# The order of the last gate-up tiles and down projections in a fused block's feed-forward

## The chip, the cores and the metric
One core of a Trainium2 chip runs the whole program in one launch. The metric is device time in microseconds (us), as the median of several runs; lower is better.

## The reference, cut to what matters
The reference runs a gated delta rule layer, a gated linear attention layer and then an attention block with a feed-forward, for 1024 tokens of width 1024 in float32. The change touches the last feed-forward and what follows it:

```python
hn = rms_norm(h, ffn_norm_g[l])
h = h + (jax.nn.silu(hn @ w_ffn_gate[l]) * (hn @ w_ffn_up[l])) @ w_ffn_down[l]
y = rms_norm(h, final_norm_g)
return y[:, PAD + N_META:]
```

`w_ffn_gate` and `w_ffn_up` are 1024 x 2816, `w_ffn_down` is 2816 x 1024.

## The kernel before, in words
**Products.** Each float32 factor is held as two rounded parts, high and low. A product is three matmuls: high by high, low by high, high by low (`passes`, L1187 to L1190). ScalarE copies the high part, VectorE subtracts it from the original for the low one.

**Units.** The feed-forward's 2816 inner columns are cut into 22 tiles of 128. A gate-up unit, gu j, computes tile j of both products, transposed (128 inner columns x 1024 tokens), in 96 matmuls of 128x512. A down unit, dn i, multiplies tiles 2i and 2i + 1 by their 256 rows of the down weights and adds to all of y: eight blocks n of 128 tokens, two halves of 512 columns each, six matmuls for each half, 96 in all. `unit_plan` (L49) writes out the order: gu 0, then for each i gu 2i+1, gu 2i+2, dn i. The last i has one gate-up tile less, so the end is dn 8, gu 19, gu 20, dn 9, gu 21, dn 10. That list has 33 entries; u is the place in it. The host lays the weights of the units out in this order too (L2911), and all five engines' programs walk through it: TensorE at L1220, ScalarE at L1749, VectorE at L2384, SyncE at L2809.

**Weights.** SyncE brings the 1 MB of unit u into `raw[u % 2]` (two rooms of 2048 columns in `arena`, at 13696 and 15744) once the parts of unit u - 2 are made (L2794, L2809). `split_unit(u)` makes the parts in `W[u % 3]`: ScalarE the high one (L1729), VectorE the low one (L2359). On both engines the split for u + 1 is called ahead of the work on a gate-up unit u, and at n == 2 inside a down unit u (L1756, L2387). Event ("wl", u) says that the parts of unit u are there.

**Activations.** When gu j is complete, ScalarE takes Silu of the gate bank pair (L1765, "sil"), VectorE multiplies by the up pair (L2406, "mul"), ScalarE copies the high part (L1767, "ah") and VectorE makes the low part (L2408, "al"). The parts of tile j lie in `AA[j % 3]`; its high part waits for the down unit that used the tile three before. dn i waits for ("al", 2i) and ("al", 2i + 1).

**Banks.** TensorE's results go to eight banks of 512 columns. gu j takes two pairs: banks 0 to 3 where j % 4 is 0 or 1 (j over 0), else 4 to 7. dn i takes the four others in turn: 4 to 7 where i is odd or for the last unit, else 0 to 3. VectorE empties each down result by adding it to y (L2393).

**The end.** With the last down unit runs the final RMS normalisation of y, block by block: Square with a sum on ScalarE (L1720), two small steps on GpSimd (L2642, L2438), scaled copy on ScalarE (L1722), product with the gain on VectorE (L2382), store by SyncE. It has two buffers, `sg`, so block n waits for the store of block n - 2.

Of the kernel before, what the change touches and what calls it, by code (L numbers as in the profile page):

```python
# [10 lines left out]
F32R = mybir.dt.float32r  # L11
I32 = mybir.dt.int32
ALU = mybir.AluOpType
ACT = mybir.ActivationFunctionType
# [11 lines left out]
FF_TILES = 22  # L26
# [22 lines left out]
def unit_plan():  # L49

    plan = [("gu", 0)]
    for i in range(FF_TILES // 2):
        plan += [("gu", j) for j in (2 * i + 1, 2 * i + 2) if j < FF_TILES] + [("dn", i)]
    return plan


# [108 lines left out]
def program(nc, I, out):  # L165
    ctx = ExitStack()
    with ctx:
# [3 lines left out]
        def sb(name, shape, dt=F32):  # L171
            t = ctx.enter_context(nc.sbuf_tensor(name, shape, dt))
            where[name] = nc.sbuf_base - 4 * int(np.prod(shape[1:]))
            return t

        def over(name, n, dt, base, at):
            return nc.alloc_sbuf_tensor_at(name, [128, n], dt, offset=where[base] + 4 * at)[:, :]
# [17 lines left out]
        arena = sb("arena", [128, AR])  # L195
# [172 lines left out]
        def skewed(a):  # L368
# [18 lines left out]
        W = [[over(f"wt{i}_{c}", 2048, F32R, base, o + j * 2048) for j, c in enumerate(("hi", "lo"))]  # L387
             for i, (base, o) in enumerate((("arena", 0), ("arena", 4096), ("w0", 0)))]
        AA = [[over(f"a{i}_{c}", 1024, F32R, base, o + j * 1024) for j, c in enumerate(("hi", "lo"))]
              for i, (base, o) in enumerate((("arena", 8192), ("w0", 4096), ("w0", 6144)))]  # L390
        sg = [arena[:, 11648 + i * 1024:12672 + i * 1024] for i in range(2)]
        order = unit_plan()


        def gdn_order(g, tiles, decay, tee, before_scan, scan_step):
# [115 lines left out]
        x_done = [("xsl", 0, 7, 0), ("xsl", 1, 7, 384)]  # L511
# [5 lines left out]
        def after_pair(j):  # L517
            return ("dn", j // 2, 7, 1)

        def pe_program(e):  # L520
# [4 lines left out]
            def place_(ring, event, emptied):  # L525
                i = ring.next()
                for b in (2 * i, 2 * i + 1) if ring.pair else (i,):
                    pe.wait_ge(tenant.get(b))
                    tenant[b] = emptied
                book.spot[event] = i  # L530
                return PP[i] if ring.pair else bank[i]
# [3 lines left out]
            def did(*event):  # L535
                return book.inc("pe_mixers", event)
# [353 lines left out]
            for g in (4, 5):  # L890
                u0 = 49 + 12 * (g - 4)
                R["p"], R["v"], R["t"], R["f"], R["r"], R["n"] = Ring([0, 1], True), Ring([4]), Ring([5]), Ring([0, 1]), Ring([6, 7]), Ring([2, 3, 4, 5] if g == 5 else [4, 5])
                ring = Ring([6, 7])
# [8 lines left out]
                for n in range(8):  # L902
                    b = place_(ring, ("gkm", g, n), ("gkc", g, n))
# [3 lines left out]
                for i in range(1 if g == 4 else 0, 4):  # L907
                    b = place_(R["p"], ("proj", u0 + i), ("pq", g, i))
# [43 lines left out]
            for hf in range(2):  # L952
# [6 lines left out]
                if hf == 0:  # L959
                    for n in range(6, 8):  # L960
                        norm2(n)
                    b = place_(R["n"], ("mTp",), ("mT",))
                    pe.wait_ge(("mrms",))
                    for k in range(8):
                        m = tr(b[:, k * 16:(k + 1) * 16], hnb[1][0:16, k * 128:(k + 1) * 128], ident[0:16, 0:16])
# [10 lines left out]
            ring = Ring([4, 5])  # L976
            for hd in range(16):
                b = place_(ring, ("rb", hd), ("vec", hd))
# [172 lines left out]
            pr, ring = Ring([0, 1, 2, 3], True), Ring([4, 5, 6, 7, 0, 1, 2, 3])  # L1151
# [22 lines left out]
            def turn(n):  # L1174
                pe.wait_ge(("hf", n))
                for hf in range(2):
                    b = place_(ring, ("hfT", n, hf), ("xf", n, hf))
                    for k in range(4):
                        c = (hf * 4 + k) * 128
                        m = tr(b[:, k * 128:(k + 1) * 128], hnf[n % 2][:, c:c + 128], ident)  # L1180
                    m.then_inc(*did("hfT", n, hf))
# [5 lines left out]
            def passes(o, l, r, c, d, first, last):  # L1187
                mm(o, l[0][:, c], r[0][:, d], first, False)  # L1188
                mm(o, l[0][:, c], r[1][:, d], False, False)  # L1189
                return mm(o, l[1][:, c], r[0][:, d], False, last)  # L1190

            def gate_up(u, j):
                low = j and j % 4 < 2
                pairs = Ring([0, 1] if low else [2, 3], True)
                got = [place_(pairs, ("fg", j), ("sil", j)), place_(pairs, ("fu", j), ("mul", j))]
                for hf in range(2):
                    if u == 0 and hf:
                        turn(7)
                    h = slice(hf * 512, hf * 512 + 512)
                    pe.wait_ge(("wl", u))  # L1200
                    for b, c in zip(got, (0, 128)):
                        for k in range(8):
                            pe.wait_ge([("xsl", hf, k, c0) for c0 in ((0,) if hf == 0 else (0, 384))])
                            m = passes(b[:, h], [a[:, k * 256 + c:k * 256 + c + 128] for a in W[u % 3]],
                                       [a[:, k, :] for a in xs[hf]], slice(0, 128), slice(0, 512), k == 0, k == 7)
                m.then_inc(*did("gu", j))

            def down(u, i, last):
                ring = Ring([4, 5, 6, 7] if i % 2 or last else [0, 1, 2, 3])
                pe.wait_ge(("wl", u), ("al", 2 * i), ("al", 2 * i + 1))  # L1210
                for n in range(8):
                    for hf in range(2):
                        b = place_(ring, ("dn", i, n, hf), ("yd", i, n, hf))
                        for x_ in range(2):
                            o = x_ * 1024 + hf * 512
                            m = passes(b, AA[(2 * i + x_) % 3], W[u % 3], slice(n * 128, (n + 1) * 128), slice(o, o + 512),
                                       x_ == 0, x_ == 1)
                        m.then_inc(*did("dn", i, n, hf))

# [6 lines left out]
        def act_program(e):  # L1226
            ac = Line(e, book)
            act = e.activation
# [9 lines left out]
            def did(*event):  # L1238
                return book.inc("act_mixers", event)
# [505 lines left out]
            def final(n):  # L1745
                rms_rows(n, sg[n % 2], ff_tiny[n % 2], "fn", ("yd", 10, n, 1),
                         ("outd", n - 2) if n >= 2 else [("al", 20), ("al", 21)])

            for u, (kind, j) in enumerate(order):  # L1749
                if kind == "dn":  # L1750
                    for n in range(8):
                        if u + 1 == len(order):
                            if n:
                                final(n - 1)
                        elif n == 2:
                            split_unit(u + 1, x_done)  # L1756
                    continue
                if u:
                    split_unit(u + 1, x_done)
                else:  # L1760
                    split_x(1, 0, 384, ("m2", 7, 1))
                    split_x(1, 384, 512, ("m2", 7, 1))
                    split_unit(1, ("m2", 7, 1), ("hfT", 6, 1))
                ac.wait_ge(("gu", j), ("al", j - 2) if j >= 2 else [("hfT", 7, 1), ("m2", 7, 1)])
                act(sg[j % 2], pair("fg", j), ACT.Silu).then_inc(*did("sil", j))  # L1765
                ac.wait_ge(("mul", j), after_pair(j - 3) if j >= 3 else None, x_done)
                act(AA[j % 3][0], sg[j % 2], ACT.Copy).then_inc(*did("ah", j))  # L1767
            final(7)

        def dve_program(e):  # L1770
# [11 lines left out]
            def did(*event):  # L1782
                return book.inc("dve_mixers", event)
# [600 lines left out]
            for u, (kind, j) in enumerate(order):  # L2384
                last = u + 1 == len(order)
                if kind == "dn":
                    for n in range(8):  # L2387
                        if n == 2 and not last:
                            split_unit(u + 1)
                        for hf in range(2):  # L2390
                            yv = y[:, n, hf * 512:hf * 512 + 512]
                            dv.wait_ge(("dn", j, n, hf), ("yd", j - 1, n, hf) if j else ("hf", n))
                            tt(yv, yv, at("dn", j, n, hf), ALU.add).then_inc(*did("yd", j, n, hf))  # L2393
                        if last and n:
                            final(n - 1)
                    continue
                if u:
                    split_unit(u + 1)
                else:
                    split_x(1, 0, 384)  # L2400
                    turn(7)
                    split_x(1, 384, 512)
                    split_unit(1)
                a = AA[j % 3]
                dv.wait_ge(("sil", j))
                tt(sg[j % 2], sg[j % 2], pair("fu", j), ALU.mult).then_inc(*did("mul", j))  # L2406
                dv.wait_ge(("ah", j))
                tt(a[1], sg[j % 2], a[0].bitcast(F32), ALU.subtract).then_inc(*did("al", j))  # L2408
# [556 lines left out]
```

## Time and profile before

| | |
|---|---|
| median of 3 runs | 3567.6 us (3566.66 to 3571.61) |
| the profiled execution, its own time | 3563.36 us |
| its span, first to last instruction | 3561.6 us |
| mean granted TensorE clock | 0.972 |
| TensorE busy | 3366.6 us, 95% |
| feed-forward's last seven and a half periods and the end | from 3086.7 us on |

Times in the views count from the start of the span. The clock is a share of 2.4 GHz, so 0.50 is the 1.2 GHz level. Matmuls are pipelined: one issues before the one ahead of it has ended, so pitch is read from starts.

### The profile page before, as it was taken

The page shows a single profiled execution, that of the slowest core. Times are in us where ns is not written, and L with a number is a line of the kernel's source. Part 1 is how long each engine was busy: PE and PEld are TensorE (multiplying, and loading weights), DVE is VectorE, ACT ScalarE, POOL GpSimd, SP SyncE. Part 2 cuts the span into 40 slices and gives each one's busy share as a digit, 9 for nine tenths or more (in the row PEclk, how much of TensorE's full clock was granted, in tenths as well). Part 3 has the DMA queues.
Part 4 walks back from the last instruction along what each step waited for, and adds up shares of the span by engine and source line. Part 5 has one row for each costly group of instructions (what it writes and reads, how often), then busy time and mean ns, then how long its engine had stood idle before and what let it go on. Part 6 is the DMA issues. An engine that isn't in the chain of part 4 may idle for free.

```text
span 3561.6 us, 46845 instructions
## 1 busy us (share of the span) xinstructions
PE 3366.6 (95%) x19401; PEld 2565.1 (72%) x19401; DVE 1623.8 (46%) x3386; ACT 1122.1 (32%) x2273; POOL 457.4 (13%) x729
## 2 busy tenths in 40 slices
PE   8999999998999989999989999899999999999997
PEld 6775876677587657757756788678844588888886
DVE  3533444353334434544552699666621323323324
ACT  4442342244234323413353222366600311111112
POOL 0210111021001242202251122000000000000000
PEclk9999999999999999999998999999999999999999
DMA  2210100111010101101111133200040011111111
GB/s 98 72 37 12 37 24 25 30 31 37 6 42 19 43 16 41 48 6 48 54 63 65 36 95 89 89 1 1 1 189 12 30 50 48 58 48 48 48 48 48
DMA packets 40079, 159.61 MB, mean 45 GB/s; under 512 B 5335, under 2 KB 10009, under 8 KB 34362
## 3 DMA queue, kind: packets, MB, share of 16 engines
q1 hardware_dynamic: 39866, 156.62, 13.1%
q8 instruction: 152, 2.49, 0.3%
q14 instruction: 61, 0.50, 0.0%
HBM read 136.68 MB, written 19.92 MB: 44 GB/s over the span
## 4 chain that ended last, share of the span: by engine, by line
PE 79%; DVE 12%; ACT 4%; POOL 2%; issue 2%; DMA 1%; SPq 0%; POOLq 0%; ACTq 0%; DVEq 0%
PE pp L552 8%; PE pp L553 8%; PE pp L554 8%; PE pp L1188 7%; PE pp L1189 7%; PE pp L1190 7%; PE pp L722 5%; DVE xT L2235 4%; PE pp L1170 3%; PE pp L1160 3%; PE pp L875 3%; PE pp L1127 2%; PE pp L1111 2%; DVE arena L2235 2%; PE pp L652 1%
## 5 line engine op out<-in xcount | busy, mean ns | idle before, releaser
L552 PE MATMUL pp<-gx_hi,pw_hi 128*128 128x512 f32 x1584 | 653.9, 413 | 28.7 <-DVE pw_lo L1788 27.9
L553 PE MATMUL pp<-gx_lo,pw_hi 128*128 128x512 f32 x1584 | 630.8, 398 | 0.0
L554 PE MATMUL pp<-gx_hi,pw_lo 128*128 128x512 f32 x1584 | 630.5, 398 | 0.0
L552 PEld LDWEIGHTS pp<-gx_hi,pw_hi 128*128 128x128 f32 x1584 | 305.4, 193 | 101.3 <-DVE pw_lo L1788 30.8
L554 PEld LDWEIGHTS pp<-gx_hi,pw_lo 128*128 128x128 f32 x1584 | 305.4, 193 | 67.7
L553 PEld LDWEIGHTS pp<-gx_lo,pw_hi 128*128 128x128 f32 x1584 | 305.8, 193 | 59.3
L1188 PE MATMUL pp<-x_hi,wt_hi 128*128 128x512 f32 x704 | 274.1, 389 | 1.1 <-DVE x_lo L2364 1.1
L1189 PE MATMUL pp<-x_lo,wt_hi 128*128 128x512 f32 x704 | 273.9, 389 | 0.0
L1190 PE MATMUL pp<-x_hi,wt_lo 128*128 128x512 f32 x704 | 273.9, 389 | 0.0
L722 PE MATMUL pp<-xT,arena 128*128 128x512 f32 x512 | 233.8, 593 | 6.3 <-DVE arena L1964 6.3
L1788 DVE TENSOR_TENSOR pw_lo<-arena,pw_hi 128x1024 fp32r<-128x1024 f32 x73 | 89.6, 1229 | 241.3 <-ACT pw_hi L1243 241.3
L1765 ACT ACTIVATE arena<-pp 128x1024 f32<-128x1024 f32 x22 | 22.6, 1029 | 557.0 <-PE pp L1190 557.0
L2406 DVE TENSOR_TENSOR arena<-arena,pp 128x1024 f32<-128x1024 f32 x22 | 26.9, 1221 | 375.0 <-ACT arena L1765 375.0
L2642 POOL TENSOR_SCALAR small<-small 128x1 f32<-128x1 f32 x16 | 3.0, 190 | 1314.0 <-ACT arena L1720 1314.0
L722 PEld LDWEIGHTS pp<-xT,arena 128*128 128x128 f32 x512 | 94.6, 190 | 94.3 <-issue 83.2
L1188 PEld LDWEIGHTS pp<-x_hi,wt_hi 128*128 128x128 f32 x704 | 132.1, 188 | 29.2 <-DVE x_lo L2364 1.4
L1189 PEld LDWEIGHTS pp<-x_lo,wt_hi 128*128 128x128 f32 x704 | 132.2, 188 | 27.5
L1190 PEld LDWEIGHTS pp<-x_hi,wt_lo 128*128 128x128 f32 x704 | 132.2, 188 | 27.1
L1188 PE MATMUL pp<-wt_hi,a_hi 128*128 128x512 f32 x352 | 139.6, 397 | 4.7 <-DVE a_lo L2408 4.7
L2393 DVE TENSOR_TENSOR y<-y,pp 128x512 f32<-128x512 f32 x176 | 115.7, 683 | 60.9 <-PE pp L1190 60.2
L1243 ACT ACTIVATE pw_hi<-arena 128x1024 fp32r<-128x1024 f32 x73 | 76.8, 1054 | 206.7 <-PE pp L554 116.0
L1189 PE MATMUL pp<-wt_lo,a_hi 128*128 128x512 f32 x352 | 138.1, 392 | 0.0
(436 smaller groups left out, 6050.8 us busy)
## 6 DMA issues: line engine op xcount, KB each, us to landing
arena<-in_tiles_dram SPq DMA_DIRECT2D x73, 512.0 KB, 3.6
arena<-in_units_dram SPq DMA_DIRECT2D x33, 1024.0 KB, 4.9
xT<-in_tiles_dram SPq DMA_DIRECT2D x27, 512.0 KB, 3.9
xT<-in_w_outs_dram SPq DMA_DIRECT2D x6, 2048.0 KB, 8.5
arena<-gates_scratch SPq DMA_DIRECT2D x16, 512.0 KB, 4.5
gates_scratch<-arena SPq DMA_DIRECT2D x11, 512.0 KB, 5.2
arena<-in_xT_dram SPq DMA_DIRECT2D x8, 512.0 KB, 8.3
y<-in_x_dram SPq DMA_DIRECT2D x1, 4096.0 KB, 14.3
```

The source lines that it names most:

```text
L552: mm(b[:, hs], wh[:, c], X[0][:, k, hs], k == 0, False)
L553: mm(b[:, hs], wh[:, c], X[1][:, k, hs], False, False)
L554: m = mm(b[:, hs], wl[:, c], X[0][:, k, hs], False, k == 7)
L722: m = mm(b, oT[:, t * 128:(t + 1) * 128], wo[:, t * 1024 + hf * 512:t * 1024 + hf * 512 + 512], t == 0, t == 3)
L875: m = mm(b, oT2[:, t * 128:(t + 1) * 128], wo[:, t * 1024 + hf * 512:t * 1024 + hf * 512 + 512], t == 0, t == 3)
L1160: m = mm(b[:, hf * 512:hf * 512 + 512], wt[:, k * 1024 + f * 128:k * 1024 + f * 128 + 128], src[:, k, hf * 512:hf * 512 + 512], k == 0, k ...
L1170: m = mm(b, mixT[f][:, n * 128:(n + 1) * 128], wt[:, (f % 4) * 1024 + hf * 512:(f % 4) * 1024 + hf * 512 + 512], f == 0, f == 7)
L1188: mm(o, l[0][:, c], r[0][:, d], first, False)
L1189: mm(o, l[0][:, c], r[1][:, d], False, False)
L1190: return mm(o, l[1][:, c], r[0][:, d], False, last)
L2235: i_ = ts(vis[i], work[i], thr[:, i - 1:i] if bit < 31 else 0.0, None, ALU.is_ge, ALU.add, accum_out=count[:, i - 1:i])
L2393: tt(yv, yv, at("dn", j, n, hf), ALU.add).then_inc(*did("yd", j, n, hf))
```

## The change
`unit_plan` swaps two entries, so that the end becomes dn 8, gu 19, gu 20, gu 21, dn 9, dn 10. With gu 21 ahead of dn 9, the room `AA[0]`, in which tile 21's parts would go, still holds those of tile 18, which dn 9 reads. They go instead into `last_aa`, two halves of `raw[1]` (arena 15744, from (33 - 2) % 2 = 1), where the raw weights of unit 31, now dn 9, lay. ScalarE's high copy of tile 21 waits for ("wl", 31) in place of an earlier down unit. `halves_of(j)` names the right room for TensorE, ScalarE and VectorE. Banks change with the order: gu 21 takes 4 to 7 (before 0 to 3), dn 9 takes 0 to 3 (before 4 to 7), dn 10 still 4 to 7. Units 30 and 31 of the weight array change places.

```diff
--- before.py
+++ after.py
@@ -51,6 +51,7 @@
     plan = [("gu", 0)]
     for i in range(FF_TILES // 2):
         plan += [("gu", j) for j in (2 * i + 1, 2 * i + 2) if j < FF_TILES] + [("dn", i)]
+    plan[-3:-1] = [plan[-2], plan[-3]]
     return plan
 
 
@@ -390,6 +391,10 @@
               for i, (base, o) in enumerate((("arena", 8192), ("w0", 4096), ("w0", 6144)))]
         sg = [arena[:, 11648 + i * 1024:12672 + i * 1024] for i in range(2)]
         order = unit_plan()
+        last_aa = [over(f"al_{c}", 1024, F32R, "arena", 13696 + (len(order) - 2) % 2 * 2048 + j * 1024) for j, c in enumerate(("hi", "lo"))]
+
+        def halves_of(j):
+            return last_aa if j == FF_TILES - 1 else AA[j % 3]
 
 
         def gdn_order(g, tiles, decay, tee, before_scan, scan_step):
@@ -1190,7 +1195,7 @@
                 return mm(o, l[1][:, c], r[0][:, d], False, last)
 
             def gate_up(u, j):
-                low = j and j % 4 < 2
+                low = j and j % 4 < 2 and j < FF_TILES - 1
                 pairs = Ring([0, 1] if low else [2, 3], True)
                 got = [place_(pairs, ("fg", j), ("sil", j)), place_(pairs, ("fu", j), ("mul", j))]
                 for hf in range(2):
@@ -1206,14 +1211,14 @@
                 m.then_inc(*did("gu", j))
 
             def down(u, i, last):
-                ring = Ring([4, 5, 6, 7] if i % 2 or last else [0, 1, 2, 3])
+                ring = Ring([4, 5, 6, 7] if i % 2 and i < 9 or last else [0, 1, 2, 3])
                 pe.wait_ge(("wl", u), ("al", 2 * i), ("al", 2 * i + 1))
                 for n in range(8):
                     for hf in range(2):
                         b = place_(ring, ("dn", i, n, hf), ("yd", i, n, hf))
                         for x_ in range(2):
                             o = x_ * 1024 + hf * 512
-                            m = passes(b, AA[(2 * i + x_) % 3], W[u % 3], slice(n * 128, (n + 1) * 128), slice(o, o + 512),
+                            m = passes(b, halves_of(2 * i + x_), W[u % 3], slice(n * 128, (n + 1) * 128), slice(o, o + 512),
                                        x_ == 0, x_ == 1)
                         m.then_inc(*did("dn", i, n, hf))
 
@@ -1763,8 +1768,8 @@
                     split_unit(1, ("m2", 7, 1), ("hfT", 6, 1))
                 ac.wait_ge(("gu", j), ("al", j - 2) if j >= 2 else [("hfT", 7, 1), ("m2", 7, 1)])
                 act(sg[j % 2], pair("fg", j), ACT.Silu).then_inc(*did("sil", j))
-                ac.wait_ge(("mul", j), after_pair(j - 3) if j >= 3 else None, x_done)
-                act(AA[j % 3][0], sg[j % 2], ACT.Copy).then_inc(*did("ah", j))
+                ac.wait_ge(("mul", j), ("wl", u + 1) if j == FF_TILES - 1 else after_pair(j - 3) if j >= 3 else None, x_done)
+                act(halves_of(j)[0], sg[j % 2], ACT.Copy).then_inc(*did("ah", j))
             final(7)
 
         def dve_program(e):
@@ -2401,7 +2406,7 @@
                     turn(7)
                     split_x(1, 384, 512)
                     split_unit(1)
-                a = AA[j % 3]
+                a = halves_of(j)
                 dv.wait_ge(("sil", j))
                 tt(sg[j % 2], sg[j % 2], pair("fu", j), ALU.mult).then_inc(*did("mul", j))
                 dv.wait_ge(("ah", j))
```

## Rows read from the trace of the kernel before

**Rows 1.** The page: span, busy time by engine, the chain that ended last.
```profile
span 3561.6 us, 46845 instructions
...
PE 3366.6 (95%) x19401; PEld 2565.1 (72%) x19401; DVE 1623.8 (46%) x3386; ACT 1122.1 (32%) x2273; POOL 457.4 (13%) x729
...
PE 79%; DVE 12%; ACT 4%; POOL 2%; issue 2%; DMA 1%; SPq 0%; POOLq 0%; ACTq 0%; DVEq 0%
```

**Rows 2.** Windows: start:end, length, busy (count) by engine, PEclk, DMA share, GB/s.
```profile
3414.20:3479.70 65.50, 65.50 (x289) 54.00 (x288) 21.99 (x25) 9.63 (x8) 0.00 (x0) 1.00 0.14 49
...
3518.10:3522.80 4.70, 0.03 (x1) 0.00 (x0) 2.45 (x2) 2.08 (x2) 0.00 (x0) 0.88 0.00 0
3522.80:3528.40 5.60, 5.55 (x13) 4.39 (x14) 0.71 (x2) 0.00 (x0) 0.00 (x0) 0.50 0.00 0
```

**Rows 3.** Timeline around gu 21's end and dn 10's start: start, length, engine, line.
```profile
3517.74 0.39 PE L1190 MATMUL pp<-x_hi,wt_lo 128*128 128x512 f32 x1
3518.17 1.02 ACT L1765 ACTIVATE arena<-pp 128x1024 f32<-128x1024 f32 x1 [36.73 <-PE pp L1190]
...
3521.57 1.23 DVE L2408 TENSOR_TENSOR a_lo<-arena,a_hi 128x1024 fp32r<-128x1024 f32 x1 [1.12 <-ACT a_hi L1767]
...
3522.85 0.80 PE L1188 MATMUL pp<-wt_hi,a_hi 128*128 128x512 f32 x1 [4.72 <-DVE a_lo L2408]
...
3527.71 0.63 PE L1190 MATMUL pp<-wt_hi,a_lo 128*128 128x512 f32 x1
...
3528.38 0.69 DVE L2393 TENSOR_TENSOR y<-y,pp 128x512 f32<-128x512 f32 x1 [1.87 <-PE pp L1190]
...
3529.10 1.06 ACT L1720 ACTIVATE arena<-y 128x1024 f32<-128x1024 f32 x1 [7.56 <-DVE y L2393]
```

**Rows 4.** Timeline of the tail: blocks 2 and 7 of the final normalisation.
```profile
3536.39 1.06 ACT L1720 ACTIVATE arena<-y 128x1024 f32<-128x1024 f32 x1 [0.93 <-DMA out_dram<-arena]
...
3551.17 1.28 DVE L2393 TENSOR_TENSOR y<-y,pp 128x512 f32<-128x512 f32 x2
...
3554.00 1.06 ACT L1720 ACTIVATE arena<-y 128x1024 f32<-128x1024 f32 x1
```

**Rows 5.** Timeline from the start of dn 9 to the start of gu 21.
```profile
3474.26 0.39 PE L1188 MATMUL pp<-wt_hi,a_hi 128*128 128x512 f32 x1
...
3477.86 1.22 DVE L2408 TENSOR_TENSOR a_lo<-arena,a_hi 128x1024 fp32r<-128x1024 f32 x1 [1.13 <-ACT a_hi L1767]
...
3479.74 0.19 PEld L1188 LDWEIGHTS pp<-wt_hi,a_hi 128*128 128x128 f32 x1 [0.30 <-DVE y L2393]
...
3481.40 2.28 DVE L2359 TENSOR_TENSOR wt_lo<-arena,wt_hi 128x2048 fp32r<-128x2048 f32 x1
...
3496.21 0.39 PE L1188 MATMUL pp<-x_hi,wt_hi 128*128 128x512 f32 x1
...
3497.02 2.29 DVE L2359 TENSOR_TENSOR wt_lo<-arena,wt_hi 128x2048 fp32r<-128x2048 f32 x1
```

**Rows 6.** Three other gaps of TensorE, then windows of 5 us behind four gaps.
```profile
1504.81 1.09 PE L850 MATMUL pp<-consts,arena 128*128 128x128 f32 x4 [3.56 <-DVE arena L1953]
...
1765.81 0.55 PE L850 MATMUL pp<-consts,arena 128*128 128x128 f32 x3 [3.43 <-DVE arena L1953]
...
1859.02 0.47 PE L552 MATMUL pp<-gx_hi,pe_hi 128*128 128x512 f32 x1 [3.43 <-DVE gx_lo L2124]
...
1504.81:1509.81 5.00, 5.00 (x18) 4.14 (x19) 1.15 (x3) 0.00 (x0) 0.00 (x0) 0.70 0.27 116
1765.81:1770.81 5.00, 5.00 (x21) 3.73 (x22) 2.35 (x5) 0.91 (x4) 0.00 (x0) 1.00 0.87 346
1859.02:1864.02 5.00, 5.00 (x15) 3.96 (x16) 4.11 (x6) 4.53 (x12) 3.17 (x7) 0.66 0.09 19
3522.85:3527.85 5.00, 5.00 (x12) 3.94 (x13) 0.69 (x1) 0.00 (x0) 0.00 (x0) 0.50 0.00 0
```

**Rows 7.** DMA issues from 3086 us on: the feed-forward's weights.
```profile
arena<-in_units_dram SPq DMA_DIRECT2D x18, 1024.0 KB, 4.9
```

## The prediction
> **What bounds the kernel now.** I read the profile's page first. TensorE is at work for 95% of the span, and the chain that ended last runs over TensorE for 79% of it [rows 1]. So time can be won in two ways only: fewer or faster matmuls, or fewer places where TensorE stands still on that chain. The change takes no matmul away. I therefore looked for places where it stands still in the feed-forward, first in the windows and then in the timeline.
>
> The windows show that the steady part has nothing to give: a period of three units (two gate-up tiles and a down projection) takes 65.50 us with TensorE busy throughout and the clock granted in full [rows 2]. The first idle stretch is the one behind the last gate-up tile, gu 21: 4.70 us in which TensorE does 0.03 us of work, and then 5.60 us at a granted clock of 0.50, which is the 1.2 GHz level [rows 2]. The timeline shows the cause. The last matmul of gu 21 issues at 3517.74; then Silu, product and the two parts of the activations go one after the other over ScalarE and VectorE until 3522.8, and only then can the first matmul of the last down projection, dn 10, issue, at 3522.85, since it needs those parts [rows 3]. Its twelve matmuls for the first 128 rows issue until 3527.71, the second addition to y starts at 3528.38, and the final normalisation of those rows at 3529.10 [rows 3].
>
> From 3529.10 to the end the bound is another one. The normalisation of row block 2 waits for the store of block 0 (0.93 us), the even blocks follow each other every 7.3 us (3536.39 - 3529.10), and the Square of block 7 starts at 3554.00, while its two additions are through at 3551.17 + 1.28 = 3552.45 [rows 4]. TensorE isn't the bound there. The tail is a rigid 3561.6 - 3529.1 = 32.5 us hung on the moment at which the first row block of y is complete. What the change is worth is the shift of that moment.
>
> **The change part by part.** *The order.* Before, the end is dn 8, gu 19, gu 20, dn 9, gu 21, dn 10; after, it is gu 19, gu 20, gu 21, dn 9, dn 10. dn 9 uses tiles 18 and 19, dn 10 uses 20 and 21. So the parts of tile 21 are made beside dn 9, whose 96 matmuls take 3496.21 - 3474.26 = 21.95 us [rows 5], against the 3522.80 - 3517.74 = 5.06 us from last issue to ready parts. The number of matmuls is unchanged, so dn 9 and gu 21 together still fill 3474.26 to 3517.97 (last issue plus one pitch). The pitch at the full clock is (3517.74 - 3496.21) / 95 = 0.2266 us [rows 3, 5].
>
> *The saving.* In the new order dn 10 issues first at 3517.97. Its twelfth matmul issues at 3517.97 + 11 x 0.2266 = 3520.46. At the full clock a matmul ends 0.39 us after its issue and at the half clock 0.63 us after it [rows 3]; before, the addition started 0.04 us after that end. So the second addition starts at 3520.46 + 0.39 + 0.04 = 3520.89 in place of 3528.38: **7.5 us earlier**. Split up: the wait is 3522.85 - 3517.97 = 4.9 us, and the half clock over the twelve matmuls is the other 2.6 us. VectorE is free for it: the last addition of dn 9 starts at about 3518.2 and takes 0.69 us, and the first of dn 10 can start only at about 3519.5.
>
> *The size of the clock's part.* It need not be the same in each execution. Three other gaps of TensorE in this trace, of 3.43 to 3.56 us, give the spread: behind two the granted clock over the next 5 us averaged 0.70 and 0.66, which is 3.0 and 3.4 us at half clock; behind one it stayed at 1.00 [rows 6]. Behind the gap of 4.72 us it was 0.50 for all of 5 us [rows 6]. Half clock for 3.0 us holds 7 of the twelve matmuls, at 0.2 us each 1.4 us: a saving of 6.3 us. So the saving lies between 4.9 (no fall) and 7.5 us (all twelve). I take 7.1, close to this gap's own row as it is the longer gap, with something off for executions in which the clock came back earlier. The Trainium skill (TensorE: Matmul & The Clock Gate, Part 1) says that the count of matmuls at the low clock varies between runs of one kernel, and names 6, 11 and 14; with 6 of them the saving would be an estimate of 4.9 + 6 x 0.2 = 6.1 us, with 12 or more the full 7.5; this trace shows one such count, the twelve of dn 10.
>
> *The split of weights and ScalarE's added wait.* The high part of tile 21 now goes where the raw weights of dn 9 lay, so ScalarE's copy waits for dn 9's low weight part. Queued behind it are the weight split for dn 10 and later the Squares; VectorE's low part of tile 21 waits for it, and behind that the additions of dn 9. In the new order that split comes right after tile 20's parts, where VectorE ends those at 3477.86 + 1.22 = 3479.08: done by about 3479.1 + 0.6 + 2.3 = 3482, with the copy that the wait guards due only some 2.3 us after gu 21's last matmul at about 3496. 14 us of slack: zero. dn 10's split moves from 3497.02 (in gu 21) to behind four additions of dn 9, as dn 9's own was at 3481.40 [rows 5]. That is 7 us into dn 9, and it is needed at its end, 12 us later: zero. Unit transfers keep their number, size and place in SyncE's queue (18 in this stretch, 4.9 us to landing [rows 7]); two of them swap contents, and each is asked for a whole unit ahead. GpSimd has nothing in this stretch until the tail.
>
> *The banks.* gu 21 takes the two upper pairs (gu 19's, empty since early gu 20), dn 9 banks 0 to 3 (gu 20's, empty some 3 us into gu 21) and dn 10 banks 4 to 7 (gu 21's, empty some 3.5 us into dn 9). A down projection that starts while VectorE still makes parts waits once for a bank, 0.30 us at 3479.74 [rows 5]. dn 9 had it behind gu 20 and has it behind gu 21: no change. dn 10 starts with empty banks and an idle VectorE: at most another 0.3, and I take none.
>
> **Sum.** 4.9 + 2.2 = 7.1 us. Against the profiled execution, which took 3563.36 us with a span of 3561.6, that is 3556.3; the median of the runs shown is 4.2 us above the profiled one, and from it 3567.6 - 7.1 = 3560.5 us.
>
> **The rivals.** *The clock's part is smaller.* The wait is gone, but in most executions the half clock had cost little or nothing: the gap of 3.43 us behind which the clock stayed speaks for it [rows 6], the full 5 us of 0.50 against. It gives 4.9 to 6.4 us, 3561.2 to 3562.7. *The clock falls in the two down projections.* This ends slower. Two down projections now stand back to back, 192 matmuls on rings of four banks that VectorE has to empty, with a wait near the start of dn 9. If such waits took the clock down to 1.2 GHz, dn 9 would cost 96 x 0.2 = 19 us more and dn 10's first block 2.4: 3567.6 - 7.5 + 21.6 = 3581.7. It decides once 37 of dn 9's 96 matmuls, 7.5 / 0.2, issue at that level. Against it: the period with such a down projection in it, waits included, shows 1.00 throughout [rows 2]. The Trainium skill (TensorE: Matmul & The Clock Gate, "A second HAM failure mode") describes just such oscillation from cycling through banks; the trace disagrees for this ring, with a granted clock of 1.00 over 65.50 us. *The tail isn't rigid.* If the end were set by the last row blocks rather than the first, the shift would be lost. Block 7 has 3554.00 - 3552.45 = 1.6 us to spare, and its matmuls move earlier by the same 5 us or more, so I see no place for it; it would give about 3567. *The order isn't what ends up on the engine*, or the parts of tile 21 are still waited for: 3567.6.
>
> **How the numbers follow.** A measurement of this kernel tells about 0.2% from no change, here 7.1 us, and my forecast lies on that bound, so the two signs share it by its two halves. Saving of 6.4 to 8 us (the forecast): 0.72, of which 0.42 lies above 7.1. Smaller clock part: 0.19. Clock falls in the down projections: 0.03. Rigid tail wrong or order without effect: 0.04. Noise beyond: 0.02, shared by both sides. So faster by over 0.2%: 0.43; within 0.2%: 0.54; slower: 0.03. The runs shown spread over 5 us, so to the savings of 4.9 and 7.5 us I add some 2.3 us of scatter at the high end and 3.6 at the low one: 3556.5 to 3565.0.
>
> **What would show it.** In the changed kernel: no idle stretch of TensorE over 0.5 us after gu 19 until the tail; a granted clock of 1.00 through dn 9 and the first block of dn 10; twelve matmuls of that block in 2.7 us; the first Square of the final normalisation some 7.5 us earlier, and 32.5 us from it to the end; VectorE's low part of tile 21 made within the first 6 us of dn 9. I am wrong if the last of these is late, if the tail lengthens, or if the first block of dn 10 waits for weights.

## The result and the profile after

The changed kernel took 3556.02 us, median of 8 runs, against 3568.16 us, median of 8 runs of the kernel before beside them: a ratio of 0.9967 with a 95% interval of 0.9957 to 0.9978. That is 12.1 us (7.9 to 15.3) where 7.1 were forecast, and 0.5 us below the stated range. The profiled execution took 3558.04 us with a span of 3556.3 us, only 5.3 us less in both than the profiled one of before. So the two traces alone already disagree with the medians, and the first question is which stretch of the kernel holds what.

The page after:

```profile
span 3556.3 us, 46846 instructions
...
PE 3362.9 (95%) x19401; PEld 2561.6 (72%) x19401; DVE 1625.3 (46%) x3386; ACT 1122.5 (32%) x2273; POOL 457.4 (13%) x729
...
PE 79%; DVE 12%; ACT 4%; POOL 2%; issue 2%; DMA 1%; SPq 0%; POOLq 0%; ACTq 0%; DVEq 0%
```

Its first lines answer to those of before [rows 1]: TensorE is busy 3.7 us less, and the shares of the chain are the same. That says little. One line of TensorE's source splits the time better. It gives all matmuls of high by high weights in gate-up units with their first and last start:

```profile
L1193 PE MATMUL pp<-x_hi,wt_hi x704: 389/389/501, 2819.5 to 3497.5; 128*128 128x512 f32 x176
```

gu 0 starts at 2819.5 us. In the kernel before it was 2817.2 us, though nothing ahead of gu 0 differs between the two programs. The mixers, which are the layers ahead of the feed-forward, ran 2.2 us longer in this execution, which has nothing to do with the change; behind gu 0 the changed kernel is faster by more than the spans say. TensorE's and VectorE's timelines around dn 10 answer to [rows 3]. First TensorE, where dn 9 ends and dn 10 begins:

```profile
3519.90 0.39 PE L1195 MATMUL pp<-wt_hi,a_lo 128*128 128x512 f32 x1
3520.13 0.39 PE L1193 MATMUL pp<-wt_hi,a_hi 128*128 128x512 f32 x1
...
3520.58 0.39 PE L1195 MATMUL pp<-wt_hi,a_lo 128*128 128x512 f32 x1
3520.81 0.39 PE L1193 MATMUL pp<-wt_hi,al_hi 128*128 128x512 f32 x1
...
3522.62 0.39 PE L1195 MATMUL pp<-wt_hi,al_lo 128*128 128x512 f32 x1
```

The parts named `al` are tile 21's, in their new room. The matmul at 3519.90 is dn 9's last and the one at 3520.13 dn 10's first. dn 10's first three read tile 20 and carry the same names as dn 9's; its fourth, at 3520.81, is the first to read tile 21. By 12 matmuls per block its first block ends with the issue at 3522.62. The pitch is 0.23 us all through, where before there were a gap of 4.72 us and a pitch of 0.43 us. On VectorE, the low part of tile 21, additions, the split for dn 10 and the addition that completes the first block:

```profile
3501.80 1.22 DVE L2413 TENSOR_TENSOR al_lo<-arena,al_hi 128x1024 fp32r<-128x1024 f32 x1 [1.13 <-ACT al_hi L1772]
3502.94 2.47 DVE L2398 TENSOR_TENSOR y<-y,pp 128x512 f32<-128x512 f32 x4
3505.33 2.28 DVE L2364 TENSOR_TENSOR wt_lo<-arena,wt_hi 128x2048 fp32r<-128x2048 f32 x1
...
3523.05 0.69 DVE L2398 TENSOR_TENSOR y<-y,pp 128x512 f32<-128x512 f32 x1 [0.67 <-PE pp L1195]
```

dn 9's first matmul issues at 3498.19. The parts are ready at 3503.02, 4.8 us into dn 9, within the 6 us that were forecast; dn 10's weights are split by 3507.6, 12.5 us before they are needed. The addition of 3523.05 is the one that stood at 3528.38 before. On ScalarE, the first Square of the final normalisation, that of block 2 behind the first store, and that of block 7:

```profile
3523.77 1.06 ACT L1725 ACTIVATE arena<-y 128x1024 f32<-128x1024 f32 x1 [20.20 <-DVE y L2398]
...
3531.05 1.06 ACT L1725 ACTIVATE arena<-y 128x1024 f32<-128x1024 f32 x1 [0.92 <-DMA out_dram<-arena]
...
3548.67 1.06 ACT L1725 ACTIVATE arena<-y 128x1024 f32<-128x1024 f32 x1
```

From 3523.77 to the end of the span are 32.53 us, against 32.50 before [rows 4]: the tail hangs unchanged on its first block. dn 9's bank wait, which stood at 0.30 us [rows 5], is there too:

```profile
3503.67 0.19 PEld L1193 LDWEIGHTS pp<-wt_hi,a_hi 128*128 128x128 f32 x1 [0.31 <-DVE y L2398]
```

and the windows over gu 21, dn 9 and dn 10's first blocks have the full clock and a busy TensorE throughout, where before stood 0.03 us of work in 4.70 us and a clock of 0.50 behind it [rows 2]:

```profile
3503.00:3519.90 16.90, 16.90 (x75) 13.76 (x74) 11.90 (x17) 0.57 (x1) 0.00 (x0) 1.00 0.00 1
3519.90:3524.90 5.00, 5.00 (x24) 4.14 (x23) 2.55 (x4) 1.13 (x2) 0.00 (x0) 1.00 0.00 0
3479.90:3498.10 18.20, 18.20 (x82) 15.08 (x81) 3.52 (x2) 1.91 (x2) 0.00 (x0) 1.00 0.00 1
```

Measured from gu 0's first matmul, the first Square comes after 704.30 us (3523.77 - 2819.47) instead of 711.87 us (3529.10 - 2817.23): 7.6 us less.

### The profile page after: what moved, and what is told of

It is laid out like the page before. It is cut to its first block, busy times and chain, and to the rows that moved or that the text cites. A ratio compares the mean times of both kernels' runs of the same rounds, so it can differ in the third digit from the quotient of the medians.

```text
span 3556.3 us, 46846 instructions
## 1 busy us (share of the span) xinstructions
PE 3362.9 (95%) x19401; PEld 2561.6 (72%) x19401; DVE 1625.3 (46%) x3386; ACT 1122.5 (32%) x2273; POOL 457.4 (13%) x729
## 4 chain that ended last, share of the span: by engine, by line
PE 79%; DVE 12%; ACT 4%; POOL 2%; issue 2%; DMA 1%; SPq 0%; POOLq 0%; ACTq 0%; DVEq 0%
PE pp L557 8%; PE pp L558 8%; PE pp L559 8%; PE pp L1193 7%; PE pp L1194 7%; PE pp L1195 7%; PE pp L727 5%; DVE xT L2240 4%; PE pp L1175 3%; PE pp L1165 3%; PE pp L880 3%; PE pp L1132 2%; PE pp L1116 2%; DVE arena L2240 2%; PE pp L657 1%
## 5 line engine op out<-in xcount | busy, mean ns | idle before, releaser
L1193 PE MATMUL pp<-wt_hi,a_hi 128*128 128x512 f32 x336 | 132.0, 393 | 0.0
L1195 PE MATMUL pp<-wt_hi,a_lo 128*128 128x512 f32 x336 | 130.8, 389 | 0.0
```

## The experiments

Three theories stood. **A**: the change saves 7.5 us at its own place, and what the medians show beyond that is scatter of the mixers between executions. **B**: the end of the kernel before costs more in most executions than in its profiled one. **C**: the changed kernel is also faster somewhere else. Every run left a profile, so each also gives the time from gu 0's first matmul to the first Square, and the tail behind it. Unless said otherwise, ratios are to the kernel before on the same chip.

### The kernel before once more
No edit but a comment.

> The kernel before, unchanged but for a comment: a control. Theory A (the change saves 7.5 us at the end of the feed-forward, and the rest of the measured 12.1 us is scatter of the mixers between executions): ratio to the kernel before within 0.999 to 1.001, yet single executions spread over some 8 to 12 us; in the profile the stretch from gu 21's last matmul to the first Square of the final normalisation is 9 to 11.4 us and the tail 32.5 us, and all else of the spread lies ahead of gu 0. Theory B (the end itself varies, and cost more in the timed executions of before than in the profiled one): that stretch or the tail differs here from the profile of before by over 1 us upwards.

Measured: ratio 1.0006 (0.9995 to 1.0016); 12 single executions from 3558.94 to 3575.02 us, and 35 of the kernel before beside them from 3557.18 to 3575.07. Its profiled execution was a long one, of 3575.02 us, 11.7 us over that of before:

```profile
L1188 PE MATMUL pp<-x_hi,wt_hi x704: 389/389/499, 2828.7 to 3528.9; 128*128 128x512 f32 x176
```

```profile
3540.74 1.06 ACT L1720 ACTIVATE arena<-y 128x1024 f32<-128x1024 f32 x1 [7.56 <-DVE y L2393]
```

gu 0 starts at 2828.7 us, 11.5 us later than in the first profile of the same program. From there to the first Square are 712.06 us (before 711.87), with 11.35 us from gu 21's last matmul to the Square (before 11.36), and the tail is 32.56 us. So of 11.7 us between two executions of one program 11.5 lie ahead of the feed-forward. The single executions spread over 16 us, more than the 8 to 12 expected. In this execution, a long one, the end cost what it had cost in the first profile, which speaks for theory A and against B.

### The change once more, twice
No edit but a comment.

> The changed kernel, unchanged but for a comment, timed once more. Theory A: 7.5 us faster than before, a ratio near 0.9979, so that the interval of the first measurement only just missed it. Theory C (the change makes something ahead of its own place faster too): 12 us again, ratio near 0.9966, with the first matmul of gu 0 earlier by some 4 us on average.

> The changed kernel unchanged, timed a third time, since the first two measurements gave 12.1 and 6.3 us. Theory A (7.5 us at the place of the change, the rest scatter of the mixers): ratio near 0.9979, between 0.997 and 0.9988; in its profile 704.3 to 704.6 us from gu 0 to the first Square. Theory C (something else is faster in the changed kernel): a ratio of 0.9966 or less again.

Measured: ratios 0.9985 (0.9975 to 0.9994) and 0.9982 (0.9969 to 0.9994), on two chips, 12 runs each (3554.68 to 3566.01 and 3545.81 to 3563.95). Both intervals contain the 0.9979 of 7.5 us, and the 0.9967 of the first measurement lies outside both. gu 0 to the first Square took 704.55 and 704.51 us, the tails 32.52 and 32.60; gu 0 started at 2825.3 and 2820.9 us, so not earlier than in the kernel before. Two executions say little of that start; over all twelve profiles it is on average 2820.2 us with the old order (five) and 2819.7 us with the new one (seven). The mean of these 24 runs is 3558.3 us, that of 66 runs of the kernel before taken with them (the control's among them) 3566.05: 7.8 us. With the eight and eight of the first measurement added it is 8.6 us, with a standard error of 1.0. Theory C falls, since it asked for a ratio of 0.9966 or less again.

That leaves scatter as the reading of the first measurement's surplus. It is argued and not shown: the interval of that measurement, 7.9 to 15.3 us, just misses 7.5, and of its sixteen executions only one, of the changed kernel, left a profile. What is on record fits. Its eight executions of the changed kernel had a mean granted clock of 0.9729 and took 3555.8 us on average, the 24 later ones 0.9722 and 3558.3 us; within these 24 the time falls by some 3.3 us for each 0.001 of clock, which accounts for most of the 2.5 us.

### The gap filled: the clock's part alone
The kernel before, with 20 extra matmuls in the gap:
```diff
             def down(u, i, last):
+                if last:
+                    b_ = bank[7]
+                    pe.wait_ge(tenant.get(7))
+                    for x_ in range(20):
+                        mm(b_, W[(u - 1) % 3][0][:, 0:128], xs[0][0][:, 0, :], True, True)
```

> The kernel before with 20 extra matmuls of 128x512 on data at hand, in the gap between gu 21 and dn 10, into a bank that dn 10 overwrites. They take 20 x 0.2266 = 4.5 us of the 4.9 us gap, so the wait stays and only the clock is kept. Theory A: granted clock 1.00 over dn 10's first twelve matmuls; from gu 21's last matmul to the first Square 8.7 to 8.8 us in place of 11.36: 2.6 us saved. Rival (the slow matmuls behind the gap aren't the clock but a cold start of the down projection): the twelve matmuls still take 0.43 us each.

TensorE's timeline: gu 21's last matmul, the 20 extra ones, and dn 10's first, second and twelfth; then the first Square on ScalarE:

```profile
3523.05 0.39 PE L1190 MATMUL pp<-x_hi,wt_lo 128*128 128x512 f32 x1
3523.27 4.70 PE L1213 MATMUL pp<-x_hi,wt_hi 128*128 128x512 f32 x20
3528.16 0.50 PE L1188 MATMUL pp<-wt_hi,a_hi 128*128 128x512 f32 x1 [0.19 <-DVE a_lo L2413]
3528.50 0.40 PE L1189 MATMUL pp<-wt_lo,a_hi 128*128 128x512 f32 x1
...
3530.79 0.39 PE L1190 MATMUL pp<-wt_hi,a_lo 128*128 128x512 f32 x1
...
3531.94 1.06 ACT L1725 ACTIVATE arena<-y 128x1024 f32<-128x1024 f32 x1 [5.08 <-DVE y L2398]
```

The granted clock over these matmuls:

```profile
3528.00:3533.20 5.20, 5.04 (x22) 4.20 (x23) 2.11 (x4) 1.15 (x2) 0.03 (x1) 1.00 0.00 0
```

The wait for tile 21's parts is still there (dn 10 issues 5.11 us behind gu 21's last matmul, as before), but the twelve matmuls now have the full clock, and from gu 21's last matmul to the first Square are 8.89 us in place of 11.36: 2.5 us, where 2.6 were expected. A slow start of the down projection as such is ruled out. This kernel still has the wait, and nothing else of the 7.5 us. gu 0 to the first Square took 709.33 us in it (3531.94 - 2822.61), against 704.49 us on average in the five profiles that have the new order and its banks, the two with another tail included. So the wait alone is worth 4.8 us. The whole kernel gave 1.0 (0.9989 to 1.001), too coarse for 2.5 us (0.9993).

### No wait for tile 21's parts
The kernel before, with tile 21's share of the down product left out and tile 20's counted twice, so its output is not the reference's:
```diff
-                pe.wait_ge(("wl", u), ("al", 2 * i), ("al", 2 * i + 1))
+                pe.wait_ge(("wl", u), ("al", 2 * i), ("al", 2 * i + 1) if not last else None)
...
-                            m = passes(b, AA[(2 * i + x_) % 3], W[u % 3], slice(n * 128, (n + 1) * 128), slice(o, o + 512),
+                            m = passes(b, AA[(2 * i + (0 if last else x_)) % 3], W[u % 3], slice(n * 128, (n + 1) * 128), slice(o, o + 512),
```

> The kernel before, in whose last down projection tile 20's parts stand in for tile 21's, so that nothing of dn 10 waits for them (tile 21's share of the down product is left out and tile 20's counted twice). The parts of tile 21 are still made, and VectorE's additions to y queue behind them. Theory A: TensorE goes on at the full clock, the low part ends at 3522.8 as before, the two additions follow at once and the first Square starts near 3524.2, 4.9 us earlier than before. A rival by which TensorE's wait is the whole matter expects the full 7.5 us here.

TensorE's timeline at gu 21's last matmul and dn 10's first; VectorE's, the low part of tile 21 and the additions behind it; the first Square:

```profile
3514.69 0.39 PE L1190 MATMUL pp<-x_hi,wt_lo 128*128 128x512 f32 x1
3514.92 0.39 PE L1188 MATMUL pp<-wt_hi,a_hi 128*128 128x512 f32 x1
...
3518.53 1.23 DVE L2408 TENSOR_TENSOR a_lo<-arena,a_hi 128x1024 fp32r<-128x1024 f32 x1 [1.13 <-ACT a_hi L1767]
3519.67 2.48 DVE L2393 TENSOR_TENSOR y<-y,pp 128x512 f32<-128x512 f32 x4
...
3520.99 1.06 ACT L1720 ACTIVATE arena<-y 128x1024 f32<-128x1024 f32 x1 [2.49 <-DVE y L2393]
```

TensorE went on without a gap, and yet the first Square came 6.30 us behind gu 21's last matmul, not the 3.9 us of the full saving: the additions stood in VectorE's queue behind the low part. That is 5.1 us less than the 11.36, where 4.9 were expected, and 0.9988 (0.9979 to 0.9997) for the whole. Had only TensorE been freed, a third of the gain would have stayed behind in VectorE's queue; moving gu 21 ahead takes the parts' making away from there as well.

### The old banks in the new order
The changed kernel, profiled in one execution (3560.75 us):
```diff
-                low = j and j % 4 < 2 and j < FF_TILES - 1
+                low = j and j % 4 < 2
...
-                ring = Ring([4, 5, 6, 7] if i % 2 and i < 9 or last else [0, 1, 2, 3])
+                ring = Ring([4, 5, 6, 7] if i % 2 or last else [0, 1, 2, 3])
```

> The changed kernel with the banks as before: gu 21 takes banks 0 to 3 right behind gu 20, dn 9 takes 4 to 7. Read from its own profile. gu 21 must now wait until VectorE has read gu 20's upper pair: Silu 1.03 and product 1.22 us behind gu 20's last matmul. Theory A: TensorE stands still for about 2.1 us at the start of gu 21 and gu 0 to the first Square takes 706.5 to 708 us in place of 704.3, the higher end if the clock falls behind a gap of that length. Rival (the bank change is of no account): 704.3 us.

TensorE's timeline at gu 20's end and gu 21's start, and windows over the gap and behind it:

```profile
3474.51 0.39 PE L1195 MATMUL pp<-x_hi,wt_lo 128*128 128x512 f32 x1
3477.36 0.47 PE L1193 MATMUL pp<-x_hi,wt_hi 128*128 128x512 f32 x1 [2.46 <-DVE arena L2411]
3477.67 0.40 PE L1194 MATMUL pp<-x_lo,wt_hi 128*128 128x512 f32 x1
...
3478.36 0.60 PE L1194 MATMUL pp<-x_lo,wt_hi 128*128 128x512 f32 x1
3478.76 0.63 PE L1195 MATMUL pp<-x_hi,wt_lo 128*128 128x512 f32 x1
```

```profile
3474.90:3477.36 2.46, 0.00 (x0) 0.03 (x1) 1.22 (x1) 1.14 (x2) 0.00 (x0) 1.00 0.00 0
3477.36:3482.36 5.00, 5.00 (x15) 3.96 (x16) 3.45 (x2) 2.75 (x2) 0.00 (x0) 0.66 0.00 0
```

gu 0 to the first Square took 708.65 us, 4.2 us more than the 704.49 us with the new banks and 0.65 us above the expected range. The gap is 2.46 us, against the 2.1 expected, and the granted clock fell to half not in it but about 1 us behind it, for some 3.4 us of the next 5 (mean 0.66), which costs 1.7 us. So the change of banks is worth 4.2 of the 7.5 us: without it the new order keeps 3.3.

### The tail: four rooms, then a pipelined one, on both orders
Four rooms, on the changed kernel (`fin` holds the two of `sg` and the two halves of `raw[0]`, free once dn 10's weights are split; VectorE's product and the stores use `fin` too, which is not shown):
```diff
-                rms_rows(n, sg[n % 2], ff_tiny[n % 2], "fn", ("yd", 10, n, 1),
-                         ("outd", n - 2) if n >= 2 else [("al", 20), ("al", 21)])
+                rms_rows(n, fin[n % 4], ff_tiny[n % 2], "fn", ("yd", 10, n, 1),
+                         ("outd", n - 4) if n >= 4 else [("al", 20), ("al", 21), ("wl", 32)])
```

> The changed kernel with four rooms for the final normalisation and nothing else of the tail changed. Read from its own profile. Theory A: no wait for a store is left (0.9 us, three times), ScalarE goes from block to block in 3.13 us, and the tail is 8 x 3.13 + 1.24 + 3.1 = 29.4 us in place of 32.5. Rival (the stores themselves are the bound): 32.5 us still.

Measured in its profile, of one execution (3551.76 us): a tail of 29.46 us.

Then also the order on ScalarE and VectorE:
```diff
+            def final(n):
+                final_square(n)
+                if n:
+                    final_copy(n - 1)
+                if n == 7:
+                    final_copy(7)
...
-                        if last and n:
-                            final(n - 1)
+                        if last and n > 1:
+                            final(n - 2)
```

> The changed kernel with another tail: four rooms for the final normalisation (the two of before and the raw weights' other room), and the Square of block n + 1 ahead of the scaled copy of block n on ScalarE, VectorE's product one block later. Theory A (the tail is hung on the first block, and is set by ScalarE's own chain and the stores, not by TensorE): ScalarE now needs 2.4 us a block, so TensorE's 2.72 us a block becomes the bound; tail 7 x 2.72 + 1.25 + 0.93 + 1.15 + 1.24 + 3.1 = 26.7 to 28 us in place of 32.5, and the whole 12 to 13 us faster than before, a ratio near 0.9965. Rival (VectorE, with 2.6 us a block, or the stores become the bound at once): tail over 30 us.

> The kernel before (gu 21 behind dn 9) with the same new tail as the pipelined one. If the two gains add: 11.36 us from gu 21's last matmul to the first Square as before, then a tail of 26.7 to 28 us, 5 us faster than before in all. If the tail's gain hangs on the new order, the tail here is over 30 us.

The pipelined tail took 26.93 us on the changed kernel and 26.91 us on the kernel before. Its ScalarE, Square and scaled copy, then VectorE, all in one period:

```profile
3534.64 1.06 ACT L1753 ACTIVATE arena<-y 128x1024 f32<-128x1024 f32 x1 [0.53 <-DVE y L2410]
...
3535.69 1.14 ACT L1757 ACTIVATE arena<-y,small 128x1024 f32<-128x1024 f32 x1
3537.36 1.06 ACT L1753 ACTIVATE arena<-y 128x1024 f32<-128x1024 f32 x1 [0.53 <-DVE y L2410]
```

```profile
3533.91 0.69 DVE L2410 TENSOR_TENSOR y<-y,pp 128x512 f32<-128x512 f32 x1 [0.30 <-PE pp L1196]
3534.52 1.22 DVE L2399 TENSOR_TENSOR arena<-arena,masks 128x1024 f32<-128x1024 f32 x1
3535.65 0.68 DVE L2410 TENSOR_TENSOR y<-y,pp 128x512 f32<-128x512 f32 x1
```

The Squares stand 2.72 us apart, twelve pitches of TensorE, and ScalarE waits for VectorE's addition each time, no longer for a store. The whole: 0.9960 (0.9947 to 0.9972) with the changed order, 0.9973 (0.9962 to 0.9984) with the old one. The old order with the new tail was forecast 5 us faster and came out 9.6 us faster (5.7 to 13.6). Its profile accounts for 6.6, within that interval: 5.6 in the tail and 1.0 ahead of it. Both gains add by the stretches, since the one ends where the other begins; the ratios are too coarse to show it.

The old order with this tail had one surprise. From gu 21's last matmul to the first Square were 10.47 us, not 11.36. TensorE's timeline, gu 21's last matmul and dn 10's first, eighth, ninth and tenth:

```profile
3518.52 0.39 PE L1191 MATMUL pp<-x_hi,wt_lo 128*128 128x512 f32 x1
3523.63 0.64 PE L1189 MATMUL pp<-wt_hi,a_hi 128*128 128x512 f32 x1 [4.72 <-DVE a_lo L2420]
...
3526.63 0.63 PE L1190 MATMUL pp<-wt_lo,a_hi 128*128 128x512 f32 x1
3527.05 0.48 PE L1191 MATMUL pp<-wt_hi,a_lo 128*128 128x512 f32 x1
3527.38 0.39 PE L1189 MATMUL pp<-wt_hi,a_hi 128*128 128x512 f32 x1
```

The same gap of 4.72 us, but here the pitch falls from 0.43 to 0.23 us after nine matmuls instead of twelve. This is the spread of the clock's part for which the prediction took off 0.4 us: it exists, yet the other two profiled executions of that order, with the old tail, had all twelve slow.

### The last idle time of the steady part
On top of the changed kernel with the pipelined tail, where `add(i, n, hf)` is the addition to y taken out of the loop, which then skips it for the first half block:
```diff
                 tt(sg[j % 2], sg[j % 2], pair("fu", j), ALU.mult).then_inc(*did("mul", j))
+                if order[u + 1][0] == "dn":
+                    add(order[u + 1][1], 0, 0)
                 dv.wait_ge(("ah", j))
```

> The changed kernel with the pipelined tail, and in addition VectorE adds the first half block of a down projection to y ahead of the low part of the last gate-up tile, while it would wait for ScalarE's high part anyway. What is left of TensorE's idle time in the steady part is one wait for a bank of 0.30 us in each down projection, which costs 65.50 - 288 x 0.2266 = 0.24 us a period. Theory: the first bank comes free 3 us earlier, ten such waits are gone, and gu 0 to the first Square takes 702.0 to 702.4 in place of 704.5 us, with a tail of 26.9 us as in the pipelined one: 15.5 us less than before, ratio near 0.9957. Rival: another bank is waited for in its place, and 704.5 us stays.

VectorE's timeline at the start of dn 9: product, the early addition, the low part:

```profile
3494.45 1.22 DVE L2427 TENSOR_TENSOR arena<-arena,pp 128x1024 f32<-128x1024 f32 x1 [15.31 <-ACT arena L1782]
3495.59 0.68 DVE L2404 TENSOR_TENSOR y<-y,pp 128x512 f32<-128x512 f32 x1
3496.79 1.22 DVE L2431 TENSOR_TENSOR al_lo<-arena,al_hi 128x1024 fp32r<-128x1024 f32 x1 [0.53 <-ACT al_hi L1784]
```

The addition fits into the time in which VectorE waited for ScalarE anyway. The waits for a bank are gone, gu 0 to the first Square took 702.35 us, within the 702.0 to 702.4 expected, the tail 26.91 us, the two together 15.1 us less than before where 15.5 were expected. The whole: 3548.4 us, 0.9960 (0.9942 to 0.9978). It can't be told from the version with the pipelined tail alone by the ratios; the profiles tell it apart by 2.2 us.

## Why the prediction was right and wrong

**The bound and the place** were read rightly. The change is worth the shift of the first row block of y. Gap and slow matmuls are both gone, the parts are made 4.8 us into dn 9, dn 9's bank wait stayed at 0.3 us, and the tail stayed at 32.5 to 32.6 us in every kernel that kept it.

**The sum** of 7.5 us was right to 0.1: 711.87 and 712.06 us against 704.49 on average (704.30 to 704.56 in five profiles). Its two terms were measured apart by the kernel with the gap filled: from the kernel before to it the clock's 2.5 us, against 2.6 in the sum, and from it to the changed kernel the wait's 4.8 us, against 4.9. The 5.1 us of the kernel without the wait are not the second term: they hold both terms, less 2.4 us for which VectorE's queue kept the addition back.

**The value taken**, 7.1 us, put the clock's part at 2.2 us, for executions in which the clock comes back early. That agrees with the profiles as far as three of them can say. In two of three profiled executions of the old order with the gap unfilled and its wait kept, all twelve matmuls were slow, and in the third nine were. gu 0 to the first Square took 711.87, 712.06 and 710.86 us in them, on average 7.1 us more than with the new order. The Trainium skill (TensorE: Matmul & The Clock Gate, Part 1) says that this count differs between runs of one kernel; the traces agree, with 12, 12 and 9 behind the same gap, though the program with 9 has another tail behind that place.

**The step that failed** is the scatter in the range: "The runs shown spread over 5 us, so to the savings of 4.9 and 7.5 us I add some 2.3 us of scatter at the high end and 3.6 at the low one". The measured 3556.02 us lies below 3567.6 - 7.5 - 3.6 = 3556.5, so the term that was too small is the 3.6. Three runs were no sample of the scatter. 86 executions of the kernel before went from 3553.89 to 3579.02 us, over 25 us with a standard deviation of 4.6, and 32 of the changed kernel from 3545.81 to 3566.01. In the twelve profiled executions of all kernels gu 0 began anywhere from 2814.3 to 2828.7 us. With eight runs a side, the difference of the medians was off by 4.6 us from what the place of the change shows. The prediction had put noise beyond its cases at a chance of 0.02. That this surplus is scatter is the reading that is left, as said above.

The bound of 0.2% was off the other way: the three measurements of the change have intervals of 0.10 to 0.13% on each side. As differences of the medians they gave 12.1, 6.3 and 7.2 us. The intervals of the last two hold 7.5 us; that of the first, which starts at 7.9, misses it by 0.4.

**The slower rival** (the clock falling in two down projections that stand back to back) didn't come: the granted clock is 1.00 over the windows of dn 9 and the start of dn 10. The Trainium skill (TensorE: Matmul & The Clock Gate, "A second HAM failure mode") describes the clock coming and going where TensorE cycles through banks; with one wait of 0.31 us in dn 9's 96 matmuls the trace doesn't show it. The rival without effect on the engine's order is excluded by the timeline. The rival with a smaller clock part, 4.9 to 6.4 us, isn't excluded for single executions: the one with nine slow matmuls gives 710.86 - 704.49 = 6.4 us. The other two profiles don't fit it.

**What stays open.** Why the mixers take up to 14 us more in one execution than in another wasn't tested by a kernel. What the traces show is that the granted clock goes with it. Windows of 20 us from the start of the span to gu 0, added up, hold about 182 us at half clock in the profile with gu 0 at 2814.3 us, 187 in the first one with 2817.2, 199 in that with 2825.3 and 206 in that with 2828.7. Half of the 24 us between the first and the last is 12 us lost, of the 14.4 between their starts. That is an association, not an experiment: it doesn't say why the low clock lasts longer in one execution than in another. A room for tile 21's parts other than the raw weights' wasn't tried.

## What to carry to other kernels

A serial hand-over between engines at the end of a loop (here 5 us of Silu, product and two parts) cost twice: TensorE waited, and then ran at the low clock. Putting one unit of independent work between making the operand and using it removed both, with a room for the operand and other banks along with it; here the banks alone were worth 4.2 of 7.5 us. And where a change is worth less than the executions scatter, measure from an event just ahead of it to one just behind it in each profile, and take the spread of the whole from many runs before giving a range.

## What was not expected of the hardware

The gap of 2.46 us that the old banks left was enough for the clock to fall: not in the gap, but 1 us after it, for 3.4 us. Of two gaps of 3.43 us elsewhere, one left it at 1.00 and behind the other it was 0.66 over the next 5 us [rows 6]. So a short gap's cost can't be read from its length alone; here it was 2.5 us of waiting and 1.7 us of slow matmuls behind it.
